# Layer 0 as one stage of 272 attention slots, with queries on partitions

**Trace summary.** The page is one execution under the profiler, slowest core; times in us unless marked ns, Lnnn a source line. Parts: engine busy times, 40 slices in busy tenths (PEclk is TensorE's granted clock), DMA queues, the critical chain, the costliest instruction groups (busy, mean ns, idle before and its releaser), DMA issues. The chain is left out here.

```text
span 5166.9 us, 66113 instructions; the slowest of 8 cores (5123.0 to 5166.9 us)
## 1 busy us (share of the span) xinstructions
PE 3863.5 (75%) x21324; PEld 1936.7 (37%) x21324; DVE 1734.0 (34%) x3705; ACT 1425.6 (28%) x2746; POOL 236.7 (5%) x258
## 2 busy tenths in 40 slices
PE   8644534467864999999995777464446599999998
PEld 1112212246652444444453333222223444444444
DVE  0111212146652333333331111484332433333332
ACT  0124324345541222222221001342112422222221
POOL 0010010000001000000000111110000100000000
PEclk9777777755557999999997989555557799999999
DMA  9843343231108444444445222432113644444443
GB/s 276 217 132 124 130 151 119 105 103 43 48 22 197 123 131 132 134 134 132 130 141 124 89 79 86 110 71 67 49 37 96 148 130 131 131 131 131 131 123 98
DMA packets 670975, 605.19 MB, mean 117 GB/s; under 512 B 107114, under 2 KB 598636, under 8 KB 662828
## 3 DMA queue, kind: packets, MB, share of 16 engines
q1 hardware_dynamic: 656612, 571.04, 37.0%
q0 software_dynamic: 14032, 29.92, 3.5%
HBM read 509.21 MB, written 121.57 MB: 122 GB/s over the span
## 5 line engine op out<-in xcount | busy, mean ns | idle before, releaser
L82 PE MATMUL pb<-t 128*128 128x512 bf16 (+5 forms) x13120 | 2589.9, 359 | 440.8 <-ACT t L607 89.4
L82 PEld LDWEIGHTS pb<-t 128*128 128x128 bf16 (+2 forms) x13120 | 1219.0, 103 | 1797.8 <-issue 742.4
L852 PE MATMUL pb<-t 128*128 128x512 bf16 x2904 | 629.6, 379 | 0.0
L1001 DVE TENSOR_TENSOR t<-t,pb 128x512 bf16<-128x512 f32 (+1 forms) x374 | 249.7, 671 | 791.9 <-PE pb L82 757.6
L919 ACT ACTIVATE t<-pb 128x512 f32<-128x512 f32 (+1 forms) x374 | 217.5, 586 | 909.1 <-PE pb L82 907.1
L852 PEld LDWEIGHTS pb<-t 128*128 128x128 bf16 x2904 | 284.2, 98 | 342.4
L942 DVE TENSOR_TENSOR t<-pb,t 128x512 f32<-128x512 f32 x264 | 182.5, 691 | 653.8 <-PE pb L852 445.5
L868 ACT ACTIVATE t<-t 128x1024 bf16<-128x1024 f32 x132 | 139.0, 1053 | 628.7 <-DVE t L944 628.7
L331 PE MATMUL pb<-ident_b,t 128*128 128x128 bf16 x272 | 30.4, 310 | 354.3 <-DVE t L450 354.3
L569 PE MATMUL pb<-t 64*128 64x128 bf16 x1792 | 239.1, 307 | 32.8 <-DMA t<-KT 32.8
L606 ACT ACTIVATE t<-t 128x640 bf16<-128x640 f32 (+1 forms) x256 | 185.1, 723 | 188.6 <-DVE t L626 185.5
(11 more groups left out here) (128 smaller groups left out, 2493.7 us busy)
## 6 DMA issues: line engine op xcount, KB each, us to landing
t<-WG SPq DMA_DIRECT2D x374, 512.0 KB, 5.3
t<-ada_w SPq DMA_DIRECT2D x24, 2048.0 KB, 11.0
t<-x SPq DMA_DIRECT2D x64, 512.0 KB, 8.5
t<-ffn_wg SPq DMA_DIRECT2D x16, 1408.0 KB, 7.9
WG<-t SPq DMA_DIRECT2D x32, 704.0 KB, 3.8
t<-ffn_wu SPq DMA_DIRECT2D x16, 1408.0 KB, 7.0
XS<-t SPq DMA_DIRECT2D x34, 512.0 KB, 9.4
t<-MIX SPq DMA_DIRECT2D x16, 1024.0 KB, 8.3
```

Of the source, the lines that this page charges most:

```text
L82: r = pe.matmul(out, lhsT=ls[i], rhs=rs[i], start=(i == 0), stop=(i == n - 1))
L852: r = e.matmul(od(i), lhsT=aT[:, jj, b * 128:(b + 1) * 128], rhs=wdr[:, jj, h * 512:(h + 1) * 512], start=(jj == 0), stop=(jj == NJ - 1))
L1001: e.tensor_tensor(out=aT[:, jj, :n], in0=sgs[g % 2][:, :n], in1=bank(K, 2 * (g % 2) + 1)[:, :n], op=ALU.mult).then_inc(*s_at.up())
```

**Starting point.**

| | before |
|---|---|
| time, median of 3 runs | 5322.5 us (5177.54 to 5328.75) |
| the profiled execution: its own time / span of its slowest core | 5168.44 us / 5166.9 us |
| TensorE busy, share of that span | 75% |
| VectorE / ScalarE / GpSimd busy | 34% / 28% / 5% |
| mean granted TensorE clock, all cores | 0.81 to 0.82 |
| first instruction of `phaseA0` | 194 us |
| first load of `phaseB0`'s K used by TensorE | 1061.7 us |
| last score matmul of `phaseB0` | 1514.8 us |
| TensorE busy between 1560 and 1600 us (start of `phaseC`) | 0.27 us |

**Computes.**

```python
def chunk_token_mlp(uv, norm_w, sgu_w, sgu_b):          # chunks of 128 tokens, 4 groups of 128 channels
    uv = jax.nn.gelu(uv)
    u, v = uv[..., :A_WIDTH], uv[..., A_WIDTH:]         # A_WIDTH = 512
    v = rmsnorm(v, norm_w)
    vg = v.reshape(B, T // A_CHUNK, A_CHUNK, A_GROUPS, A_GROUP_CH)
    gate = jnp.einsum('gpq,bnqgc->bnpgc', sgu_w, vg) + sgu_b.T[None, None, :, :, None]
    return u * gate.reshape(B, T, A_WIDTH)

def neighbourhood_attention(q, k, v, k_ctx, v_ctx, rel_bias):   # 8 heads of 64; window of 8 rows x 16 columns
    ...
    def row_block(r):
        ...
        s_nb = jnp.einsum('bqhd,bwkhd->bhqwk', qr, kb).astype(jnp.float32) * scale + bias[None].astype(jnp.float32)
        s_nb = jnp.where(col_mask[:, None, :], s_nb, NEG_INF).reshape(B, H, GRID_W, wr * GRID_W)
        s_cx = jnp.einsum('bqhd,bchd->bhqc', qr, k_ctx).astype(jnp.float32) * scale
        p = jax.nn.softmax(jnp.concatenate([s_nb, s_cx], axis=-1), axis=-1).astype(v.dtype)
        ...

def ab_mixer(h, hc, w_in, w_out, ...):                  # h: modulated rmsnorm of x, hc: of the context
    p = h @ w_in                                        # 1024 -> 2560: u, v, q, k, v of the heads
    a_out = chunk_token_mlp(p[..., :O_NA_Q], sgu_norm_w, sgu_w, sgu_b)
    b_out = neighbourhood_attention(q_l, k_l, v_l, k_c, v_c, rel_bias)
    y = jnp.concatenate([a_out, b_out], axis=-1) @ w_out
    # the context tokens take the same way, with full attention among themselves
```

**Modification.**

`phaseA0` and `phaseB0` become `phaseM0`. A list of slots is made ahead; a slot has at most one attention unit (one head, 128 queries) and a few pieces of work ("items") of the projection and gating of the next tiles. All engines go through the same list. In slot k TensorE does the scores of unit k, the slot's items, the transposes of P of unit k-1 and the output of unit k-2. The context blocks are taken first, then the latent ones, all 8 heads of a block in a row.

- Scores have queries on partitions: up to 576 neighbour columns and 256 of the context in one PSUM tile. The bias is put there by matmuls with the identity, as a high and a low bf16 part (4 matmuls, 1152 columns).
- VectorE takes the negated row maximum of all 832 columns; ScalarE's one exponent has it as its bias and accumulates the row sum.
- P is transposed on TensorE, 7 pieces into one PSUM bank, and copied out by ScalarE and VectorE in turns. The output of 8 heads is normalised at once.
- Q, K and V stay in SBUF, as a ring of 3 latent tiles and the context; `QT`, `KT` and `VT` are gone.
- The FFN weights are turned into bf16 by 32 DMAs from DRAM to DRAM on GpSimd's queue. GpSimd also splits the biases; the bias tiles of the four edge blocks (0, 1, 30 and 31) are loaded and split behind those DMAs in its order.
- The projection's items take turns in two PSUM banks (three before). The gate's bias comes by a matmul.

Items: X, XR, XH normalise; F transposes and modulates; K, V, Q project; R is the projection of u and v of a whole tile with gelu (8 groups of 8 matmuls); GS, GR, VN normalise v; GT is the gate; OT transposes the output.

```diff
-def phaseA0(K):
+def m0_units():
+    return [(i, h) for i in [32, 33] + list(range(32)) for h in range(8)]
...
+def m0_slots():
+
+    units = m0_units()
+    out = []
+
+    def window(U, at):
+        for o in range(U):
+            k = sum(u is not None for u, _ in out)
+            items = list(at.get(o, ()))
+            if k >= 11 and (k - 11) % 8 == 0:
+                items.append(("OT", (k - 11) // 8))
+            out.append((k, items))
+
+    def plan(tau, U):
+        s = U // 16
+        at = {}
+
+        def put(o, *items):
+            at.setdefault(o, []).extend(items)
+        if tau >= 1:
+            nb = 2 if tau == 1 else 4
+            put(0, ("R", tau - 1))
+            for b in range(nb):
+                put(2 * b + 3 if s > 1 else b + 3, ("GS", tau - 1, b))
+            put(11 if s > 1 else 7, ("GR", tau - 1))
+            for b in range(nb):
+                put((13 + b // 2 * 2) if s > 1 else 8, ("VN", tau - 1, b))
+            for b in range(nb):
+                put((17 + 2 * b) if s > 1 else 9 + b, ("GT", tau - 1, b))
+        if tau <= 8:
+            for q in range(2):
+                put((1 + q) * s, ("F", tau, q))
+            for c in range(4):
+                put((3 + c) * s, ("K", tau, c))
+                put((7 + c) * s, ("V", tau, c))
+                put((11 + c) * s, ("Q", tau, c))
+        if tau < 8:
+            for b in range(4):
+                put((15 + 2 * b) if s > 1 else 4 + b, ("X", tau + 1, b))
+            put(23 if s > 1 else 9, ("XR", tau + 1))
+            for b in range(4):
+                put((25 + b // 2 * 2) if s > 1 else 10 + b // 2, ("XH", tau + 1, b))
...
+    window(16, plan(1, 16))
+    window(16, plan(2, 16))
+    for tau in range(3, 9):
+        window(32, plan(tau, 32))
+    window(48, plan(9, 32))
+    nu = len(units)
+    for k in range(4):
+        out.append((nu + k, [("OT", (nu + k - 11) // 8)] if (nu + k - 11) % 8 == 0 else []))
+    return out
...
+def phaseM0(K):
...
+        def mb(m):
+            return bank(K, 6 + m % 2)
...
+        def keys(i):
+
+            if i >= 32:
+                return 0, 0
+            if i in edge:
+                return (0 if i < 2 else 3584), 512
+            return 128 * i - 256, 576
...
         def gpsimd(e):
...
+            for h in range(8):
+                e.wait_ge(*s_bi[h % 2].landed(h // 2 + 1))
+                e.tensor_copy(out=bhi[:, h, :], in_=bst[h % 2][:, :]).then_inc(*s_bh.up())
+                e.wait_ge(*s_bh.at(h + 1))
+                e.tensor_tensor(out=blo[:, h, :], in0=bst[h % 2][:, :], in1=bhi[:, h, :], op=ALU.subtract).then_inc(*s_bl.up())
+            for l in range(2):
+                for m, nm in enumerate(("ffn_wg", "ffn_wu")):
+                    for kc in range(KC):
+                        e.dma_start(out=K.WGb[l][m][kc * 128:(kc + 1) * 128, :], in_=K.inp[nm][l][kc * 128:(kc + 1) * 128, :]).then_inc(*s_cv.dma())
+            for n, k in enumerate(eu):
+                e.wait_ge(*s_be[n % 2].landed(n // 2 + 1))
+                if n >= 2:
+                    e.wait_ge(*s_qk.at(eu[n - 2] + 1))
+                e.tensor_copy(out=ehi[n % 2][:, :], in_=est[n % 2][:, :]).then_inc(*s_eh.up())
+                e.wait_ge(*s_eh.at(n + 1))
+                e.tensor_tensor(out=elo[n % 2][:, :], in0=est[n % 2][:, :], in1=ehi[n % 2][:, :], op=ALU.subtract).then_inc(*s_el.up())
+            e.wait_ge(*s_cv.landed(32))
...
+            def scores(k):
+                i, h = units[k]
+                jp, hb = h // 2, (h % 2) * 64
+                sp = K.PB[k % 2]
...
+                if i in edge:
+                    n = eu.index(k)
+                    e.wait_ge(*s_el.at(n + 1))
+                    e.matmul(sp[:, 0:512], lhsT=K.ident_bf[:, :], rhs=ehi[n % 2][:, :], start=True, stop=False)
+                    e.matmul(sp[:, 0:512], lhsT=K.ident_bf[:, :], rhs=elo[n % 2][:, :], start=False, stop=False)
+                elif i < 32:
...
+                    for part, first in ((bhi, True), (blo, False)):
+                        e.matmul(sp[:, 0:512], lhsT=K.ident_bf[:, :], rhs=part[:, h, 0:512], start=first, stop=False)
+                        e.matmul(sp[:, 512:576], lhsT=K.ident_bf[:, :], rhs=part[:, h, 512:576], start=first, stop=False)
...
+                for c, w, at in pieces(i):
+                    r = e.matmul(sp[:, c:c + w], lhsT=qT[hb:hb + 64, jp, pos(i):pos(i) + 128], rhs=kT[hb:hb + 64, jp, at:at + w], start=(c >= keys(i)[1]), stop=(c >= keys(i)[1] or c + w in (512, keys(i)[1])))
+                r.then_inc(*s_qk.up())
+
+            def turn(k):
+                i, _ = units[k]
+                e.wait_ge(*s_exp.at(k + 1))
+                if k:
+                    turned(e, k - 1)
+                else:
+                    e.wait_ge(*s_hi.at(2))
+                for j, (c, w, _) in enumerate(chunks(i)):
+                    r = e.transpose(out=ptp[0:w, j * 128:(j + 1) * 128], in_=Ps[k % 2][:, c:c + w], identity=K.ident_bf[:, :])
+                r.then_inc(*s_tp.up())
...
+            def mix(k):
+                i, h = units[k]
+                turned(e, k)
...
+                for j, (c, w, vb) in enumerate(ch):
+                    r = e.matmul(ob[:, h * 64:(h + 1) * 64], lhsT=PTs[k % 2][0:w, j * 128:(j + 1) * 128], rhs=vS[0:w, vb, h * 64:(h + 1) * 64],
+                                 start=(j == 0), stop=(j == len(ch) - 1))
+                r.then_inc(*s_pv.up())
+
...
+                elif kind == "GT":
...
+                    e.matmul(mb(m), lhsT=ones64[:, :], rhs=gbias[:, :], start=True, stop=False)
+                    for g in range(4):
+                        gs = slice(g * 128, (g + 1) * 128)
+                        r = e.matmul(mb(m)[:, gs], lhsT=vns[j % 4][:, gs], rhs=sguw[:, g, :], start=False, stop=(g == 3))
+                    r.then_inc(*s_mm.up())
...
+            for k, items in slots:
+                if k is not None and k < NU:
+                    scores(k)
+                for it in items:
+                    item(it)
+                if k is not None and 0 <= k - 1 < NU:
+                    turn(k - 1)
+                if k is not None and 0 <= k - 2 < NU:
+                    mix(k - 2)
 
...
+            def exps(k):
+                i, h = units[k]
+                n = keys(i)[1] + 256
...
+                    e.wait_ge(*s_ri.at(k // 8 - 1))
+                e.activation(out=Ps[k % 2][:, :n], in_=K.PB[k % 2][:, :n], func=AF.Exp, bias=mns[k % 2][:, 0:1],
+                             accum_out=rsum[(k // 8) % 2][:, h:h + 1]).then_inc(*s_exp.up())
+
+            def turned_out(k):
+                n = len(chunks(units[k][0])) * 128
+                e.wait_ge(*s_tp.at(k + 1))
+                if k >= 2:
+                    e.wait_ge(*s_pv.at(k - 1))
+                e.copy(out=PTs[k % 2][:, :n], in_=ptp[:, :n]).then_inc(*s_pa.up())
...
+            for k, items in slots:
+                if k is not None and k < NU:
+                    exps(k)
+                for it in items:
+                    item(it)
+                if k is not None and 0 <= k - 1 < NU and (k - 1) % 2 == 0:
+                    turned_out(k - 1)
...
         def vector(e):
...
+            def rowmax(k):
+                n = keys(units[k][0])[1] + 256
+                e.wait_ge(*s_qk.at(k + 1))
+                if k >= 2:
...
+                e.tensor_reduce(out=mns[k % 2][:, 0:1], in_=K.PB[k % 2][:, :n], axis=mybir.AxisListType.X, op=ALU.max, negate=True).then_inc(*s_max.up())
...
+            def turned_out(k):
+                n = len(chunks(units[k][0])) * 128
+                e.wait_ge(*s_tp.at(k + 1))
+                if k >= 2:
+                    e.wait_ge(*s_pv.at(k - 1))
+                e.tensor_copy(out=PTs[k % 2][:, :n], in_=ptp[:, :n]).then_inc(*s_pd.up())
...
+            def normed(b):
...
+                e.tensor_tensor(out=otk[b % 2][:, :].rearrange("p (h d) -> p h d", d=64), in0=ob.rearrange("p (h d) -> p h d", d=64),
+                                in1=rinv[:, :].unsqueeze(2).broadcast_to([128, 8, 64]), op=ALU.mult).then_inc(*s_on.up())
...
+            for k, items in slots:
+                if k is not None and k < NU:
+                    rowmax(k)
+                for it in items:
+                    item(it)
+                if k is not None and 0 <= k - 1 < NU and (k - 1) % 2:
+                    turned_out(k - 1)
+                if k is not None and 0 <= k - 2 < NU and (k - 2) % 8 == 7:
+                    normed((k - 2) // 8)
...
-def phaseB0(K):
...
-        phaseA0(K)
-        phaseB0(K)
+        phaseM0(K)
         phaseC(K, 0)
```

More of the change, by code:

```diff
@@ L202, in ntok, with m0_tile @@
     return 512 if t < 8 else 256
-def phaseA0(K):
+def m0_tile(tau):
+    return 8 if tau == 0 else tau - 1
+def m0_units():
[38 more added lines that the diff above has]
+                put((25 + b // 2 * 2) if s > 1 else 10 + b // 2, ("XH", tau + 1, b))
+        return at
```

(161 more changed lines are left out.)

620 lines of the change are left out of this document (256 added, 364 removed).

**Predicted.** Two successive stages, neither filling TensorE, were taken to bound the kernel; merged, 272 slots at 3.3 us (900 us) plus some 80 us before the first make about 990, 370 less than 5,168: 4,800 us, range 4,630 to 5,010.

**Outcome.** Change in run time: -2.5%.

| | before | after |
|---|---|---|
| median of 10 runs each | 5291.64 us (5172.18 to 5457.4) | 5082.59 us (5053.2 to 5382.07) |
| ratio to the kernel before, 95% interval | | 0.9748 (0.9692 to 0.9804) |
| issue of the next stage's first weight load | 1572.6 us | 1447.4 us |

The kernel became 2.5% faster (2.0 to 3.1% by the interval), some 130 us of 5,168, where 7% had been forecast. The 125 us by which the next stage starts earlier are nearly all of it. The ratio and the 5,168 us leave out executions that ran longer at a lower clock, but the one that was profiled after the change is of that kind (5,315 us, with the FFN stage of layer 1 at a clock of 0.81), so only its layer 0 stage is read here. In that stage its pace is that of a kernel that differs only in GpSimd's order and was profiled at 4,962 us (3.64 us a slot in slots 112 to 144 and 3.83 in slots 208 to 240, in both).

A forecast was written before the change was run, and what follows sets the result against it.

The forecast's parts named there:

- a burst of DMAs: GpSimd, slots 16 to 31: edge biases may wait behind 32 large DMAs; called a smaller loss, no time given.
- TensorE's own work in a slot: Merged stage: 2.85 us of TensorE per slot, from unit 1.6, projection 1.1, gating and the rest 0.15.
- The term for one attention unit: TensorE per unit: 0.85 us for 1984 score and bias columns, 0.46 seven transposes, about 0.28 output: 1.6 us.
- The overlap: Merged stage: single bank of transposed P and R slot cost overlap, so 2.85 us of TensorE becomes 3.3 a slot.
- The clock as the way to the other side: Merged stage: short matmuls hold clock at 0.50, about 5.5 us a slot, kernel near 5,380 us; chance called little.
- ScalarE and VectorE: Merged stage, per slot: ScalarE needs 2.3 us and VectorE 2.1, so TensorE leads, but not by much.

**Why the prediction was wrong.**

The direction was right: one stage in which projection and attention fill each other's gaps ends earlier than the two stages did, and the clock, which had been 0.50 in the attention stage, stayed near full. The size was wrong: 4,800 us with a range up to 5,010 were forecast, and the ratio of 0.9748 stands for about 5,038 us. The forecast had the stage at 990 us, 80 ahead of the first slot, 900 for the slots at 3.3 us, and 10 behind. It took 1,253: 64, 1,178 and 11. All of the miss lies in the slots, 278 us, less 16 us by which the first slot came sooner. The kernel missed by less, 238 us, mainly because the two stages before had ended at 1,573 us and not at 1,560.

**The main cause: a burst of DMAs that the forecast named and priced at nothing (160 of the 278 us).** The change turns the FFN weights into bf16 with 32 DMAs from DRAM to DRAM, issued within 16 us. They filled all 16 DMA engines from 260 to 486 us. The load of the third bias tile of the edge blocks was issued by SyncE at 314.6 us and took 171.5 us to land, where the two before the burst took 3.4, and TensorE stood still for 149.4 us in one wait for that tile. Slots 0 to 16, in which a load of `x` came late, lost another 14 us. With the same DMAs issued one every 7 slots, and the first edge tiles ahead of them, the kernel took 0.9462 of the kernel before instead of 0.9748, the stage ended 160 us earlier, and the slots from 48 to 240 got at most 0.07 us longer. The forecast said that slots 16 to 31 might wait since GpSimd issues the DMAs ahead of the tiles in its own order. The place was right and the mechanism wrong: issuing all 32 took GpSimd 16 us, and it was ready for the tiles at 274.8 us. What was full were the DMA engines behind it. The order counts, but it is about half: with the edge tiles first and the burst behind them the kernel took 0.9611, because stores of 128 KB then took 102 us to land and their buffers were not free.

The sizes that could have said so were at hand: the FFN's gate and up weights of both layers are 46 MB to read and 23 MB to write, and the projection stage before moved them as 32 pieces of 1.4 MB, four with each of the first eight tiles, through two buffers, each load waiting for the cast of the piece two before. That was the pacing that the change took away. The Trainium skill, "DMA: Bandwidth & Descriptors", section "Queues, rings and completion order", says that a DMA engine takes turns between its queues by whole packets. The trace agrees in its counts: in the 80 us from 320 to 400 us the converting queue moved 570 packets and the plain one 574, and in the next 80 us 543 and 540. A packet of the converting DMAs held its engine for 2.15 us and one of the plain queue for 0.15 us, so the plain queue got a packet through only every 2.2 us on each engine, and whatever stood in it, the edge tile's load behind four loads of `x` and two stores, crawled. No run here shows the turns one by one.

**TensorE's own work in a slot: 2.85 us forecast, at most 3.37 measured (most of the other 118 us).** The 3.37 us are the slot of a kernel with a short row maximum, in which TensorE hardly waits; 0.08 us of them are still idle time. The term for one attention unit was 1.6 us, from columns at the pace of long matmuls. In the trace of the changed kernel a unit without any item of projection or gating takes 2.09 us at full clock, from 900.53 to 902.62 us, from the second long bias matmul of one unit to that of the next (L499 the bias, L518 the transposes, L532 the output):

```profile
900.53 0.38 PE L499 MATMUL pb<-t,ident_b 128*128 128x512 bf16 x1
...
901.33 0.79 PE L518 MATMUL pb<-ident_b,t 128*128 128x128 bf16 x7
...
901.96 0.58 PE L532 MATMUL pb<-t 128*128 128x64 bf16 x7
...
902.62 0.38 PE L499 MATMUL pb<-t,ident_b 128*128 128x512 bf16 x1
```

That leaves 1.29 of the 3.37 us for the items, where 1.25 were forecast, so the unit's term is the one that was mis-sized. Bias and scores need 1.04 us where 0.85 were forecast, seven transposes 0.61 to 0.63 instead of 0.46, the output about 0.41 instead of 0.28. Part of it is a pause of 0.24 us before the scores' first weight load, when TensorE goes from matmuls of 128 rows to ones of 64. With the scores contracted over all 128 rows the pause was halved, a unit without items fell from 2.08 to 1.87 us and the mean slot from 3.37 to 3.25 us (a single run). The rest is spread over many short matmuls, which cost more than their columns: an output matmul has 64 columns and takes 59 ns (0.41 us for seven), where 64 columns at the long matmuls' pace are 27. The Trainium skill, "TensorEngine Tiling (Array Packing)", "Key Properties", says that a change of the tiling mode drains TensorE; the pause, and that it was halved with full rows, agree with that.

A smaller part lies in the first slots, where the forecast spread the projection evenly and the list does not. Slots 16 to 32 carry the projection of a whole tile in 16 slots, and even with the DMAs spread out they took 5.42 us each, 34 us more than 16 slots at 3.3; in 9 of these TensorE waited for GpSimd's split of edge tiles.

**The overlap: 0.45 us a slot forecast for what TensorE loses beside its work, 0.32 measured, 0.40 with the idle time that the 3.37 us still hold.** This step held. With the DMAs spread out, a slot of 3.69 us is 3.37 of nearly pure work and 0.32 of waits and lower clock. With the row maximum cut from 832 to 64 columns, which leaves TensorE's work untouched, the slot fell to 3.37 us, TensorE's idle time from 25 to 12 us in 500 and the mean clock rose from 0.95 to 1.00. With the low part of the bias left out of the scores, 576 of 1984 columns, the slot fell by 0.06 us only, as the waits for the copy of P rose from 19.2 to 30.3 us in 500 and the clock fell to 0.90. So TensorE's work and the chain of maximum, exponent and copy bind together: a piece taken from one comes back in the other.

**The clock as the way to the other side.** The forecast's main rival was a clock of 0.50 in the whole stage, with a kernel slower than before. It did not come: the clock was 0.91 to 0.99 from 600 to 1300 us. In the last 48 slots, which have no projection of a new tile to fill the gaps, it fell to 0.65 from 1300 to 1400 us.

**ScalarE and VectorE.** Forecast at 2.3 and 2.1 us a slot; between 620 and 1220 us they were busy about 58% and 53% of the time, 2.1 and 1.9 us a slot. This step held.

What stays open: of the 0.48 us by which a unit's work was forecast too small, only what the change of rows costs was isolated by a run, 0.21 us in a unit without items and 0.12 us in the mean slot; why these differ is not known. How the rest is shared between loads, short outputs and PSUM tiles was only read from the timeline, and the DMA work left out altogether was not tried.

**What to carry to other kernels.**

When a change drops a staging loop (load, cast, store) for direct DMAs, it drops that loop's pacing too: ask what is urgent on the DMA engines while the whole lot is in flight, and tie each piece to the progress of the stage. Price a chain of short matmuls from rows of short matmuls at the same clock, with a term for each change of row count, rather than from columns at the pace of long ones. Where one engine's work and a chain through the others are about equal, taking away a piece of one buys little: here 576 of 1984 columns bought 0.06 us a slot, and where the waits grew, the clock fell as well.

**What the runs showed of the hardware.**

- 32 casting DMAs from DRAM to DRAM, of 1.4 MB read and 0.7 MB written each, kept all 16 DMA engines full for 225 us at 112 GB/s, with packets of 2.15 us. Plain transfers of another queue slowed down by tens of times: a store of 128 KB took 102 to 172 us, and 2.3 us when the same DMAs came one every 7 slots. While both queues were full they moved the same number of packets (570 and 574 in 80 us).
- Issuing those 32 DMAs took GpSimd 16 us; its queue did not hold it up.
- Ahead of the 64-row matmuls, coming from 128-row ones, TensorE's weight load was idle for 0.24 us each time; with 128 rows throughout it was 0.12 us, and a unit took 1.87 us instead of 2.08 (the mean slot 3.25 instead of 3.37).
- Taking 0.8 us off VectorE's reduction raised TensorE's mean clock from 0.95 to 1.00 over 500 us, though TensorE's instructions were the same.
